# A ring of four weight buffers whose low parts overwrite the raw weights, with three high buffers

## What was changed

The raw weights land in four buffers, and the low part of a job is written over its raw weights, in place; three buffers hold high parts. A load now waits for the last product of the job four before. A high part waits for the last product of the job three before, and up to three jobs behind the stage's own are planned for splitting instead of two. The flag for jobs that need no split, which no job sets, and its bookkeeping are gone. The scratch that is kept for GpSimd's own DMAs is set to 1024 bytes.

```diff
 class Core:
-    RAW = 2
-    SPLIT = 2
+    LOW = 4
+    HIGH = 3
     ROOM = 2048
...
-        self.raw = ctx.enter_context(nc.sbuf_tensor("w_raw", [P, self.RAW, self.ROOM], F32))
-        self.ring = pair_of(nc, ctx, "w", [P, self.SPLIT, self.ROOM])
+        with ExitStack() as landing:
+            self.raw = landing.enter_context(nc.sbuf_tensor("w_raw", [P, self.LOW, self.ROOM], F32))
+        lo = ctx.enter_context(nc.sbuf_tensor("w_lo", [P, self.LOW, self.ROOM], F32R))
+        hi = ctx.enter_context(nc.sbuf_tensor("w_hi", [P, self.HIGH, self.ROOM], F32R))
+        self.ring = Pair(hi, lo)
...
     def load(self, sp):
-        while self.issued < min(self.taken + self.RAW + self.SPLIT, len(self.jobs)):
+        while self.issued < min(self.taken + self.LOW, len(self.jobs)):
             j = self.issued
...
-                    sp.wait_ge(*self.low_done.at(self.turn[j - self.RAW] + 1))
+            if j >= self.LOW:
+                sp.wait_ge(*self.mm.at(self.release[j - self.LOW]))
...
     def high_parts(self, act, upto=None):
-            if n >= self.SPLIT:
-                needed = self.release[self.whole[n - self.SPLIT]]
+            if j >= self.HIGH:
+                needed = self.release[j - self.HIGH]
                 if upto is not None and needed > upto:
                     return
                 act.wait_ge(*self.mm.at(needed))
...
     def start_weights(self, sp):
         self.load(sp)
-        to = min(self.issued, self.taken + self.SPLIT)
-        new = [j for j in self.whole[self.split_n:] if j < to]
-        self.plan += new
-        self.split_n += len(new)
+        self.planned = max(self.planned, min(self.issued, self.taken + self.HIGH))
...
                     if 1 <= n <= 4:
-                        for j in C.plan[C.low_n:C.high_at[0]]:
+                        for j in range(C.low_n, C.high_at[0]):
                             C.low_quarter(pool, j, n - 1)
...
-    nc = _bacc.Bacc("TRN2", target_bir_lowering=False, num_devices=1)
+    nc = _bacc.Bacc("TRN2", target_bir_lowering=False, num_devices=1, dynamic_dma_scratch_size=1024)
```

More of the change, by code:

```diff
@@ L151, in begin @@
     def begin(self, jobs):
-        self.jobs, self.issued, self.taken, self.split_n = jobs, 0, 0, 0
-        self.landed = [self.sem(f"landed{i}") for i in range(self.RAW)]
+        self.jobs, self.issued, self.taken, self.planned = jobs, 0, 0, 0
+        self.landed = [self.sem(f"landed{i}") for i in range(self.LOW)]
         self.mm = self.sem("products_done")
@@ L158, in begin @@
         self.high_n = self.low_n = 0
-        self.plan = []
         self.mm_n = 0
         self.release = {}
-        whole = [j for j in range(len(jobs)) if not jobs[j][3]]
-        self.turn = {j: n for n, j in enumerate(whole)}
-        self.whole = whole
     def take(self, n=1):
@@ L172, in raw_w, with low_parts @@
         nk, n = self.jobs[j][:2]
-        return self.raw[:, j % self.RAW, 0:nk * n].rearrange("p (k n) -> p k n", k=nk)
+        return self.raw[:, j % self.LOW, 0:nk * n].rearrange("p (k n) -> p k n", k=nk)
     def w(self, j):
         nk, n = self.jobs[j][:2]
-        s = self.turn[j] % self.SPLIT
-        return Pair(*(x[:, s, 0:nk * n].rearrange("p (k n) -> p k n", k=nk) for x in (self.ring.hi, self.ring.lo)))
+        return Pair(*(x[:, s, 0:nk * n].rearrange("p (k n) -> p k n", k=nk)
+                      for x, s in ((self.ring.hi, j % self.HIGH), (self.ring.lo, j % self.LOW))))
     def load(self, sp):
-        while self.issued < min(self.taken + self.RAW + self.SPLIT, len(self.jobs)):
+        while self.issued < min(self.taken + self.LOW, len(self.jobs)):
             j = self.issued
[L185 to L192, removed]
-                    sp.wait_ge(*self.low_done.at(self.turn[j - self.RAW] + 1))
+            if j >= self.LOW:
+                sp.wait_ge(*self.mm.at(self.release[j - self.LOW]))
             for ap, k0, c0 in self.jobs[j][2]:
                 nk, n = ap.shape[1], ap.shape[2]
-                sp.dma_start(self.raw_w(j)[:, k0:k0 + nk, c0:c0 + n], ap).then_inc(*self.landed[j % self.RAW].up(16))
+                sp.dma_start(self.raw_w(j)[:, k0:k0 + nk, c0:c0 + n], ap).then_inc(*self.landed[j % self.LOW].up(16))
             self.issued += 1
[L199 to L204, removed]
+    def low_parts(self, pool, upto=None):
+        upto = self.planned if upto is None else upto
+        for j in range(self.low_n, upto):
+            pool.wait_ge(*self.high_done.at(j + 1))
             low_part(pool, self.w(j), self.raw_w(j)).then_inc(*self.low_done.up(1))
+        self.low_n = upto
     def low_quarter(self, pool, j, quarter):
@@ L211, in low_quarter @@
         if quarter == 0:
-            pool.wait_ge(*self.high_done.at(self.turn[j] + 1))
+            pool.wait_ge(*self.high_done.at(j + 1))
         if ks.start == ks.stop:
@@ L219, in high_parts @@
     def high_parts(self, act, upto=None):
-        while self.high_n < len(self.plan):
-            j = self.plan[self.high_n]
-            n = self.turn[j]
-            if n >= self.SPLIT:
-                needed = self.release[self.whole[n - self.SPLIT]]
+        while self.high_n < self.planned:
+            j = self.high_n
+            if j >= self.HIGH:
+                needed = self.release[j - self.HIGH]
                 if upto is not None and needed > upto:
@@ L231, in high_parts @@
                 act.wait_ge(*self.mm.at(needed))
-            if upto is not None and j >= self.RAW and self.jobs[j - self.RAW][3] and self.release[j - self.RAW] > upto:
-                return
-            act.wait_ge(*self.landed[j % self.RAW].at(self.landed_value(j)))
+            act.wait_ge(*self.landed[j % self.LOW].at(self.landed_value(j)))
             act.activation(self.w(j).hi, self.raw_w(j), ACT.Copy).then_inc(*self.high_done.up(1))
@@ L238, in landed_value @@
     def landed_value(self, j):
-        return sum(16 * len(self.jobs[i][2]) for i in range(j % self.RAW, j + 1, self.RAW))
+        return sum(16 * len(self.jobs[i][2]) for i in range(j % self.LOW, j + 1, self.LOW))
     def await_w(self, pe, j):
[L242 to L245, removed]
+        pe.wait_ge(*self.low_done.at(j + 1))
     def start_weights(self, sp):
         self.load(sp)
-        to = min(self.issued, self.taken + self.SPLIT)
-        new = [j for j in self.whole[self.split_n:] if j < to]
-        self.plan += new
-        self.split_n += len(new)
+        self.planned = max(self.planned, min(self.issued, self.taken + self.HIGH))
     def weights(self, block):
@@ L1416, in w_in @@
     def w_in(c0, n):
-        return (KD, n, [(cols(w["w_in"], l, c0, n), 0, 0)], False)
+        return (KD, n, [(cols(w["w_in"], l, c0, n), 0, 0)])
     def tail(n):
@@ L1421, in tail @@
         return in_pieces(w_in, O_GATE + 512 * n, 512) + [
-            (KD + 4, P, [(cols(w["w_in"], l, O_MERGE + D * n + P * f, P), 0, 0), (wb[:, :, P * f:P * f + P], KD, 0)], False)
+            (KD + 4, P, [(cols(w["w_in"], l, O_MERGE + D * n + P * f, P), 0, 0), (wb[:, :, P * f:P * f + P], KD, 0)])
             for f in range(KD)]
@@ L1426, in up @@
         full = w[name][bass.ds(l, 1)].rearrange("a (k p) n -> p (a k) n", p=P)
-        return lambda c0, n: (nk, n, [(full[:, :, c0:c0 + n], 0, 0)], False)
+        return lambda c0, n: (nk, n, [(full[:, :, c0:c0 + n], 0, 0)])
     def memory(c0, n):
-        return (KD, n, [(cols(w["mem_w_kv"], l, c0, n), 0, 0)], False)
+        return (KD, n, [(cols(w["mem_w_kv"], l, c0, n), 0, 0)])
     def mixed(c0, n):
-        return (KD, n, [(cols(w["w_out"], l, c0, n), 0, 0)], False)
+        return (KD, n, [(cols(w["w_out"], l, c0, n), 0, 0)])
     rest = [(cols(w["w_in"], l, O_AK + 256, 196), 0, 0), (cols(w["w_in"], l, O_BKR, 32), 0, 196)]
-    jobs = in_pieces(w_in, O_AQ, 512) + [w_in(O_AK, 256), (KD, 228, rest, False)]
+    jobs = in_pieces(w_in, O_AQ, 512) + [w_in(O_AK, 256), (KD, 228, rest)]
     jobs += in_pieces(w_in, O_BQ, 384) + in_pieces(w_in, O_BKV, 256)
@@ L2144, in second_jobs, with of @@
 def second_jobs(w):
-    def of(name, l, as_it_comes=False):
-        return lambda c0, n: (KD, n, [(cols(w[name], l, c0, n), 0, 0)], as_it_comes)
+    def of(name, l):
+        return lambda c0, n: (KD, n, [(cols(w[name], l, c0, n), 0, 0)])
     def ffn_jobs(l):
@@ L2153, in ffn_jobs @@
             jobs += [(KD, 256, [(cols(w["ffn_w_in_2"], l, P * f, P), 0, 0),
-                                (cols(w["ffn_w_in_2"], l, DFF + P * f, P), 0, P)], False)
+                                (cols(w["ffn_w_in_2"], l, DFF + P * f, P), 0, P)])
                      for f in range(FB // 2 * half, FB // 2 * (half + 1))]
-            jobs += [(FB // 2, P, [(out[:, FB // 2 * half:FB // 2 * (half + 1), P * f:P * f + P], 0, 0)], False)
+            jobs += [(FB // 2, P, [(out[:, FB // 2 * half:FB // 2 * (half + 1), P * f:P * f + P], 0, 0)])
                      for f in range(KD)]
@@ L2161, in head @@
         return (KD, P * len(parts), [(cols(w["hg_w_in_2"], 0, D * q + P * h, P), 0, P * n)
```

(9 more changed lines are left out.)

## The program it belongs to

```python
for l in range(DEPTH):                                # first block, DEPTH = 2
    xn = rms_norm(h, norm_g[l])
    (a_q, ..., gates, merge) = jnp.split(xn @ w_in[l], offsets, axis=-1)
    branches = (dsa_branch(...), mla_branch(...), diff_branch(...), sgu_branch(...), memory_branch(...))
    mixed = functools.reduce(jnp.add, [
        jax.nn.sigmoid(merge[:, :, n]) * ((o * jax.nn.silu(gates[:, :, n])) @ w_branch[l, n])
        for n, o in enumerate(branches)])
    h = h + mixed @ w_out[l]
...
for i in range(DEPTH):                                # second block: na_mixer, then hgrn2_mixer
    out_lat, out_ctx = mixer(h_lat, h_ctx, ...)
    x_lat = x_lat + g1 * out_lat
    x_lat = x_lat + g2 * swiglu(rms_norm_2(x_lat, norm2_g[i]) * (1 + sc2) + sh2, ffn_w_in[i], ffn_w_out[i])
    ...

def swiglu(h, w_in, w_out):
    a, u = jnp.split(h @ w_in, 2, axis=-1)
    return (jax.nn.silu(a) * u) @ w_out
```

## The kernel as it stood

| what | value |
|---|---|
| runs | 4369.09, 4374.3, 4376.89 us |
| profiled execution, span | 4369.1 us |
| TensorE (PE) busy | 3936.3 us, 90% |
| weight load of TensorE (PEld) busy | 3344.9 us, 77% |
| VectorE (DVE) busy | 1683.2 us, 39% |
| ScalarE (ACT) busy | 1444.4 us, 33% |
| GpSimd (POOL) busy | 1394.0 us, 32% |
| HBM over the span | 73 GB/s |

### Profiler output for the unedited kernel

How to read it: one execution, slowest core, us unless ns; L and a number is a source line. 1 busy time by engine, 2 the same in 40 slices (tenths; PEclk the granted TensorE clock), 3 DMA queues, 4 the chain that set the end, 5 groups by cost and what they waited for, 6 DMA issues and landing times. The chain is left out here.

```text
span 4369.1 us, 56680 instructions
## 1 busy us (share of the span) xinstructions
PE 3936.3 (90%) x22940; PEld 3344.9 (77%) x22940; DVE 1683.2 (39%) x3643; ACT 1444.4 (33%) x2330; POOL 1394.0 (32%) x517
## 2 busy tenths in 40 slices
PE   6899989999889998999989999999997888868998
PEld 5677878787767787878779887888886777757776
DVE  4825152322482514232351464211123756563111
ACT  3434242232243424223232463211113444432221
POOL 2121323333312132333322211222222656643333
PEclk8899999999889899999989999999998989979999
DMA  3131414333213142433312201112222111112332
GB/s 110 39 103 41 129 51 143 114 104 111 72 39 99 40 124 61 134 115 121 111 51 67 65 19 39 49 53 69 64 58 63 35 34 39 39 36 71 92 85 75
DMA packets 480271, 323.54 MB, mean 74 GB/s; under 512 B 31545, under 2 KB 476300, under 8 KB 480012
## 3 DMA queue, kind: packets, MB, share of 16 engines
q1 hardware_dynamic: 426304, 268.58, 21.3%
q10 hardware_dynamic: 53708, 51.33, 3.6%
HBM read 316.13 MB, written 2.16 MB: 73 GB/s over the span
## 5 line engine op out<-in xcount | busy, mean ns | idle before, releaser
L87 POOL TENSOR_TENSOR w_lo<-w_raw,w_hi 128x2048 fp32r<-128x2048 f32 (+6 forms) x329 | 1154.3, 3513 | 2655.5 <-ACT w_hi L235 2655.1
L235 ACT ACTIVATE w_hi<-w_raw 128x2048 fp32r<-128x2048 f32 (+3 forms) x278 | 471.8, 1698 | 1152.0 <-PE psum L279 1126.3
L277 PE MATMUL psum<-xF_hi,w_hi 128*128 128x512 f32 x1232 | 501.4, 407 | 61.8 <-POOL w_lo L87 20.0
L279 PE MATMUL psum<-xF_hi,w_lo 128*128 128x512 f32 x1232 | 491.9, 399 | 0.0
L278 PE MATMUL psum<-xF_lo,w_hi 128*128 128x512 f32 x1232 | 489.4, 397 | 0.0
L277 PE MATMUL psum<-ffn_h_hi,w_hi 128*128 128x512 f32 (+1 forms) x1056 | 380.3, 360 | 28.2 <-POOL w_lo L87 19.5
L279 PE MATMUL psum<-ffn_h_hi,w_lo 128*128 128x512 f32 (+1 forms) x1056 | 377.9, 358 | 0.0
L278 PE MATMUL psum<-ffn_h_lo,w_hi 128*128 128x512 f32 (+1 forms) x1056 | 377.5, 357 | 0.0
L277 PEld LDWEIGHTS psum<-xF_hi,w_hi 128*128 128x128 f32 x1232 | 237.3, 193 | 120.2 <-issue 50.0
L279 PEld LDWEIGHTS psum<-xF_hi,w_lo 128*128 128x128 f32 x1232 | 236.5, 192 | 54.1
L278 PEld LDWEIGHTS psum<-xF_lo,w_hi 128*128 128x128 f32 x1232 | 237.7, 193 | 50.2
(11 more groups left out here) (540 smaller groups left out, 8307.8 us busy)
## 6 DMA issues: line engine op xcount, KB each, us to landing
w_raw<-in_w_in_dram SPq DMA_DIRECT2D x54, 1024.0 KB, 5.3
ada_w<-in_ada_w_dram ACTq DMA_DIRECT2D x48, 1024.0 KB, 5.1
w_raw<-in_ffn_w_in_dram SPq DMA_DIRECT2D x88, 512.0 KB, 5.1
w_raw<-in_w_in_dram SPq DMA_DIRECT2D x82, 512.0 KB, 4.2
w_raw<-in_ffn_w_out_dram SPq DMA_DIRECT2D x32, 704.0 KB, 4.6
w_raw<-in_w_branch_dram SPq DMA_DIRECT2D x80, 256.0 KB, 4.5
w_raw<-in_hg_w_in_dram SPq DMA_DIRECT2D x32, 512.0 KB, 4.7
w_raw<-in_na_w_qkv_dram SPq DMA_DIRECT2D x12, 1024.0 KB, 5.1
```

Of the source, the lines that this page charges most:

```text
L87: return eng.tensor_tensor(pair.lo, src, pair.hi.bitcast(F32), ALU.subtract)
L235: act.activation(self.w(j).hi, self.raw_w(j), ACT.Copy).then_inc(*self.high_done.up(1))
L277: pe.matmul(out, left.hi, right.hi, start=first, stop=False)
L279: return pe.matmul(out, left.lo, right.hi, start=False, stop=last)
```

## Forecast, written ahead of the run

TensorE, busy 90% of the span, was taken to bound the kernel. Gains of 45 us in the first layers and last feed-forward plus 20 us in the scan, about 65 us, gave 4310 us, between 4275 and 4350.

## Timing with the edit

Change in run time: -2.2%.

The changed kernel takes 4276.0 us (median of four runs, 4271.2 to 4279.1) against 4371.7 us before (four runs): 0.9779 of the time, 95% interval 0.9766 to 0.9792. That is 95.7 us less. The time lies inside the range by 1 us, and the gain is 31 us more than the 65 us of the sum.

A forecast was written before the change was run, and what follows sets the result against it.

The forecast's parts named there:

- the range: Whole kernel: the time was predicted to lie between 4275 and 4350 us, with 4310 us as the forecast.
- the 65 us of the sum: Whole kernel: the predicted gain, 45 us plus 20 us in the scan, about 65 us.
- The mechanism of the forecast: Weight split: two buffers let TensorE wait for w_lo, 87.4 us in all; the change gives one more job of lead.
- 45 us were counted: First layers and last feed-forward: nearly all of 53 us of waits expected to go, entered as 45 us.
- 20 us were counted: Scan: the gain expected out of 34.3 us of TensorE's waits for w_lo, 20 us.
- the landing buffers as safe: Loads: waiting for the product four before, which ends ahead of the low part awaited until now, they start no later.
- that discount: Scan: part of the 34.3 us turns into waits for GpSimd's factors, which already hold TensorE 58.8 us; 20 us counted.
- summed at 19.5 us: Last feed-forward: TensorE's waits for w_lo there, 19.5 us, nearly all expected to go.
- the first layers' 27.1 us: Two first layers: TensorE's waits for w_lo there, 27.1 us, nearly all expected to go.
- the 6.6 us of the wait that I had put to the attention: Attention: the 6.6 us of TensorE's waits for w_lo left for it; the sum names no gain there.
- The rival that did not come: Scan: third split of each stage falls between GpSimd's factors, adding 39 us; chance of slower by over 0.2% was 0.05.
- Said to cost nothing: GpSimd's DMA scratch: smaller costs nothing, since the kernel's loads go through the queues of SyncE and ScalarE.

## Afterwards

### Why the direction was right and the sum too small

**The main cause.** The forecast was that TensorE stands for finished weights because the split has a lead of two jobs, and that a third high buffer ends this. That is what happened: the matmuls' waits for low parts of weights went from 87.4 us to none (those of the weight loads from 91.1 to 14.9 us), and with two high buffers in the changed kernel they are back at 87.2 us and the time at 4362.3 us, 0.9973 of the kernel before against 0.9779 with it. About 85 of the 96 us hang on that one buffer (0.0194 of 4372 us). The kernel with two high buffers also plans only two jobs past the stage's own; against a kernel that plans two but has three high buffers (4260.4 us) the buffer is worth 102 us. The mechanism of the forecast held.

**The sum.** The spans of the two profiles differ by 91.8 us. Where 45 us were counted, in the first layers and the last feed-forward, 37.4 us came, the loss at the start taken off; where 20 us were counted, in the scan, 38.9 us came, with the one wait that I had put to it; and the attention, where nothing was counted, gave 15.5 us. One term was too large and two were too small, so that the time still fell 1 us inside the range was luck.

**Its condition.** I had taken the landing buffers as safe, since a load would start no later than before. For four buffers this holds: ScalarE's waits for loads of weights came to 7.1 us in all, 5.4 us before. But the fourth landing buffer is a condition of the gain: with three landing and three high buffers the kernel took 4471.3 us, slower than before by 97 us, though TensorE waited only 6.1 us for low parts. A load and the high part that reads it then wait for the same product, and ScalarE stands in its queue for the landing, with the work behind it that TensorE needs: its idle time ahead of high parts grew from 1152.0 to 1923.5 us.

**The scan.** I counted 20 of the 34.3 us of waits and expected the rest to turn into waits for GpSimd's factors. The step that failed is that discount. Between the scan's first factors and its last projection the waits for low parts were 28.4 us; those for factors grew by only 7 us, 33.2 to 40.2, and the stretch got 33.1 us shorter, more than the waits themselves. The rest is the clock, for which the sum had no term: 363.7 us of busy time at a granted clock of 0.92 became 352.0 at 0.96. Behind the first of the six stalls the granted clock was 0.50 for 3.8 us, with the matmuls 0.43 us apart instead of 0.23; with the stall gone the same products run at 1.00. With two high buffers the busy time was 363.4 us at 0.92 again.

**The last feed-forward and what is before it.** Its waits were summed at 19.5 us, and 27.4 us went from the last projection of the scan on. Two parts: one more wait of 5.8 us in the output projection, which I had put to the scan, and the cost of a stall beyond the wait. With two high buffers a stall was listed with 1.09 us, but a job took 12.55 us with it and 11.20 in the changed kernel, 1.35 us. I had also missed why there is a wait at all: not that the split takes longer than a job, but that ScalarE comes to it only after the first half of the job, in its program order.

**The first layers and the attention.** Nearly all of the first layers' 27.1 us were to go, and with them the 6.6 us of the wait that I had put to the attention; it lies near 2200 us, before the attention's first product at 2246 us, so it counts here to the first layers. Of these waits, 33.6 us in all, the layers gave 20.2 us, and the start cost 4.4 us. Low parts that come earlier come at other moments, and some met VectorE's work: three low parts in a row at the start instead of two, and one in the first layer over a copy. TensorE's waits for the low part of `b_cq`, which is made beside a low part of weights, went from 5.3 to 10.5 us. With one job less planned past the end of a stage these layers were 30 us shorter still, though the three at the start stayed (first product at 44.1 us); how much of the loss in the layers is such meetings stays open. The attention and what follows gave 15.5 us without any wait for w_lo there; 13.5 of them also come with two high buffers, so they belong to the landing side of the change. In that kernel the waits for two other loads in SyncE's queue fell by 11 us there (7.7 to 1.0 and 9.0 to 4.6). Why they fell was read from the program and not tested by itself. I had no term for this.

**The rival that did not come.** It was feared that a third split in each scan stage falls between GpSimd's factors, at 39 us. The number of low parts per stage doesn't depend on the number of buffers, only their lead does: GpSimd's busy time in that stretch is 265.5 us after and 266.7 before. At most the 7 us by which TensorE's waits for factors grew could be of this kind.

**The scratch.** Said to cost nothing: alone it gave 0.9986 (0.9977 to 0.9996), close to that, with no row that explains the 0.14%.

### What to carry to other kernels

In a chain of load, convert and use, count for each buffer what event frees it and which engine waits there in program order: here one more converted buffer paid only because the raw one was loaded early enough that the converting engine didn't stand for the landing. A wait in the list is not the gain from ending it. In the scan 28.4 us of waits were worth 33.1 us, for the clock came back with them; in the first layers 33.6 us were worth 20.2 us, for other waits took their place. Where the granted clock falls behind a stall, look at the busy time of the same work at both levels. And when work of GpSimd moves to an earlier time, look at which VectorE instructions it will meet there.

### What the runs showed of the hardware

The cost of a meeting between GpSimd and VectorE was not expected. The start of the changed kernel, timeline of the two engines and the first matmul behind them:

```profile
25.13 13.42 POOL L87 TENSOR_TENSOR w_lo<-w_raw,w_hi 128x2048 fp32r<-128x2048 f32 x3 [24.69 <-ACT w_hi L219]
25.15 4.54 DVE L1368 TENSOR_TENSOR lower_bounds<-hg_top,hg_exps 128x16 f32<-128x16 f32 x1
29.72 4.42 DVE L1369 TENSOR_SCALAR lower_bounds<-lower_bounds 128x16 f32<-128x16 f32 x1
34.17 4.40 DVE L1372 TENSOR_TENSOR lam_sums<-lam_sums 128x1 f32<-128x1 f32 x1
...
39.12 0.16 DVE L1372 TENSOR_TENSOR lam_sums<-lam_sums 128x1 f32<-128x1 f32 x1
...
40.05 1.08 PE L566 MATMUL psum<-consts 128*128 128x128 f32 x4 [19.76 <-DVE row_gains L1374]
```

Three low parts run back to back, and each holds one instruction of VectorE for 4.40 to 4.54 us; the instruction at L1372, on one element per partition, takes 0.16 us when it runs free. With two high buffers there are two low parts here (8.95 us in all), two held instructions, and TensorE's wait for `row_gains` is 16.4 us instead of 19.8. In the changed kernel the third meeting is about what the start lost, 4.4 us to the first product with weights. The Trainium skill, SBUF — State Buffer, section "Who interferes with whom", says that GpSimd's ports are VectorE's second pair, held as an exclusive lock for a whole instruction, and that a VectorE instruction with two SBUF inputs, against a GpSimd instruction that reads SBUF, or a copy or tensor_scalar in a two-port mode, is fully blocked when GpSimd issued first; the rows above agree, at 4.4 to 4.5 us per meeting.
